# Two narrow projections with the weight columns, not the tokens, as TensorE's stationary operand

## The diff under test

For each narrow projection the operands change places: a tile of `narrow_w` (128 features x 48 or 16 columns) is the stationary operand, and the 256 tokens of `act_high` or `act_low` move. The result, 48 or 16 rows of 256 tokens, is copied from PSUM to SBUF, by ScalarE for the gates and by VectorE for the time steps, and two transposes per projection bring it back to tokens on partitions, after the first half tile of the next group. The sigmoid moves from half tile 0 to 1 and reads both token tiles at once, and two waits for `small_copied` move to later places.

```diff
@@ -282,6 +282,8 @@
         square_places = [big[:, D + N * n:D + N * (n + 1)] for n in range(4)] + [places[:, N * n:N * (n + 1)] for n in range(4)]
         scale_diagonal = logits2[:, 0, 0:T].rearrange("p (i t) -> p i t", i=TT)
         squares = big[:, 0:D]
+        gate_rows = places[:, 0:T]
+        dt_rows = logits2[:, 1, 0:T]
         norm2_rows, norm3_rows, norm4_rows = o1, o2, o2
 
 
@@ -341,6 +343,8 @@
         tables_done = sem("tables_done")
         tables_copied = sem("tables_copied")
         narrow_split = sem("narrow_split")
+        narrow_done = sem("narrow_done")
+        narrow_copied = sem("narrow_copied")
         small_done = sem("small_done")
         small_copied = sem("small_copied")
         cmp_pe = sem("cmp_pe")
@@ -735,13 +739,30 @@
                         m = pe.transpose(bank[:, 4 + b % 4, P * j:P * j + P], qk2[:, i, at:at + P], ident[:, :])
                     m.then_inc(turned, 1)
 
+            def narrow_product(at, width):
+
+                for kt in range(KT):
+                    m = mm3(bank[0:width, at, 0:T], parts(narrow_w, slice(None), slice(width * kt, width * (kt + 1))),
+                            parts((act_high, act_low), slice(None), kt, slice(None)), kt == 0, kt == KT - 1)
+                m.then_inc(narrow_done, 1)
+
+            def turn_narrow(n, at, width, src):
+
+                pe.wait_ge(narrow_copied, n)
+                for t in range(TT):
+                    m = pe.transpose(bank[:, at, width * t:width * (t + 1)], src[0:width, P * t:P * t + P], ident[0:width, 0:width])
+                m.then_inc(small_done, 1)
+
             def scan_step(step):
 
-                if step in (1, 3):
+                if step == 0:
+                    turn_narrow(2, 7, SSM_HEADS, dt_rows)
+                elif step in (1, 3):
                     n = step // 2
                     pe.wait_ge(xbc_silu, n + 1)
                     pe.wait_ge(turned_read, READ0[4])
-                    pe.wait_ge(small_copied, 2)
+                    if n == 1:
+                        pe.wait_ge(small_copied, 2)
                     for i in range(TT):
                         for j in range(4):
                             m = pe.transpose(bank[:, 4 + 2 * n + i, P * j:P * j + P], xbc[:, 4 * n + j, P * i:P * i + P], ident[:, :])
@@ -872,10 +893,11 @@
 
             def compress(p):
 
-                if p in (1, 2):
+                if p == 0:
+                    turn_narrow(1, 5, GATES, gate_rows)
+                elif p in (1, 2):
                     v = p - 1
                     pe.wait_ge(cmp_dve, 2)
-                    pe.wait_ge(small_copied, 1)
                     for l in range(CMP_LEN):
                         m = mm(bank[0:2 * CMP_PAD, 6 + v, 0:P], cmp_in[:, v, l, :, :].rearrange("p g c -> p (g c)"),
                                cmp_w1[:, v, l, :], start=l == 0, stop=l == CMP_LEN - 1)
@@ -889,6 +911,7 @@
                     m.then_inc(cmp_pe, 1)
                 elif p == 6:
                     pe.wait_ge(cmp_dve, 5)
+                    pe.wait_ge(small_copied, 1)
                     for g in range(2):
                         m = mm(bank[DH * g:DH * g + DH, 4, 0:CMP_PAD], cmp_w2[:, 0, :], cmp_hid[:, g, 0, :])
                     for g in range(2):
@@ -944,11 +967,7 @@
                                 parts(w, every, k, slice(P, N)), first, last)
                 m.then_inc(half_used[h[0]], 1)
             pe.wait_ge(narrow_split, 2)
-            for t in range(TT):
-                for kt in range(KT):
-                    m = mm3(bank[:, 5 + t, 0:GATES], parts(acts, every, kt, slice(P * t, P * t + P)),
-                            parts(narrow_w, every, slice(GATES * kt, GATES * kt + GATES)), kt == 0, kt == KT - 1)
-            m.then_inc(small_done, 1)
+            narrow_product(7, GATES)
 
 
             product_group("w_in_t", 2, between=compress)
@@ -1090,11 +1109,7 @@
                 product_group("w_in_2_t", g)
             pe.wait_ge(narrow_split, 4)
             pe.wait_ge(turned_read, READ0[4])
-            for t in range(TT):
-                for kt in range(KT):
-                    m = mm3(bank[:, 6 + t, 0:SSM_HEADS], parts(acts, every, kt, slice(P * t, P * t + P)),
-                            parts(narrow_w, every, slice(SSM_HEADS * kt, SSM_HEADS * (kt + 1))), kt == 0, kt == KT - 1)
-            m.then_inc(small_done, 1)
+            narrow_product(6, SSM_HEADS)
             for g in range(3, 11):
                 if g == 8:
                     pe.wait_ge(turned_read, READ0[5])
@@ -1770,6 +1785,9 @@
 
             def front_step(step):
 
+                if step == 0:
+                    dve.wait_ge(narrow_done, 2)
+                    dve.tensor_copy(dt_rows[0:SSM_HEADS, :], bank[0:SSM_HEADS, 6, 0:T]).then_inc(narrow_copied, 1)
                 if -16 <= step < -12 or -8 <= step < -4 or 0 <= step < 4:
                     n = (step + 16) // 8
                     convolve(4 * n, step % 8)
@@ -1777,7 +1795,7 @@
                     dve.wait_ge(small_done, 2)
                     for t in range(TT):
                         cols = slice(SSM_HEADS * t, SSM_HEADS * (t + 1))
-                        m = dve.scalar_tensor_tensor(dt_tmp[:, 0, cols], bank[:, 6 + t, 0:SSM_HEADS], stat[:, 14 + t:15 + t],
+                        m = dve.scalar_tensor_tensor(dt_tmp[:, 0, cols], bank[:, 7, cols], stat[:, 14 + t:15 + t],
                                                      rows[:, 1, :], ALU.mult, ALU.add)
                     m.then_inc(small_copied, 1)
                     dve.wait_ge(small_copied, 2)
@@ -2147,10 +2165,11 @@
             for p in range(QUAD):
                 split_high(half("w_in_t", p + LOOKAHEAD, 2))
                 if p == 0:
+                    act.wait_ge(narrow_done, 1)
+                    act.activation(gate_rows[0:GATES, :], bank[0:GATES, 7, 0:T], ACT.Copy).then_inc(narrow_copied, 1)
+                elif p == 1:
                     act.wait_ge(small_done, 1)
-                    for t in range(TT):
-                        m = act.activation(gate1[:, t, :, :].rearrange("p h b -> p (h b)"), bank[:, 5 + t, 0:GATES], ACT.Sigmoid)
-                    m.then_inc(small_copied, 1)
+                    act.activation(gate1.rearrange("p i h b -> p (i h b)"), bank[:, 5, 0:TT * GATES], ACT.Sigmoid).then_inc(small_copied, 1)
                 elif p == 3:
                     act.wait_ge(cmp_pe, 1)
                     act.activation(cmp_hid_rows[0:2 * CMP_PAD, :, :], bank[0:2 * CMP_PAD, 6:8, 0:P], ACT.Gelu_apprx_tanh
```

## The computation

```python
# block 1: NSA_GATE_W = 48 of PROJ_WIDTH columns
(q_a, kc, vc, ks, vs, kw, vw, gate_a, q_b, k_b, v_b) = jnp.split(xn @ w_in, offs, axis=-1)
gate_a = jax.nn.sigmoid(gate_a).reshape(B, S, GA, NSA_HPG, 3)
...
# block 2: the last SSM_HEADS = 16 of IN_COLS columns of xn @ w_in_2 are the time steps dt
```

## Baseline

| what | before |
|---|---|
| time, median of 3 (lowest to highest) | 3246.22 us (3239.74 to 3250.47) |
| the profiled execution: its own time, its span | 3253.51 us, 3251.7 us |
| TensorE matmul busy (PE) | 3164.2 us, 97% |
| TensorE weight load busy (PEld) | 2898.6 us, 89% |
| VectorE busy (DVE) | 1944.8 us, 60% |
| ScalarE busy (ACT) | 1494.5 us, 46% |
| chain that ended last | PE 89%, DVE 5%, ACT 2%, DMA 2%, issue 2% |
| mean granted clock of TensorE | 0.982 of full speed |

### One profiled run, no edit

One profiled execution on the slowest core, in us unless ns is written; L12 is line 12 of the kernel. 1 busy time (PEld: TensorE's weight loads), 2 busy tenths in 40 slices (PEclk: granted clock), 3 DMA queues, 4 the chain that ended last, 5 costly groups with the idle time before them and its releaser, 6 DMA issues.

```text
span 3251.7 us, 52640 instructions
## 1 busy us (share of the span) xinstructions
PE 3164.2 (97%) x20546; PEld 2898.6 (89%) x20546; DVE 1944.8 (60%) x2679; ACT 1494.5 (46%) x2001; POOL 13.9 (0%) x27
## 2 busy tenths in 40 slices
PE   7999989999999999999999999999999999998999
PEld 7988779999999999988888888897788999998887
DVE  4356657974666665455555555666566666666444
ACT  3244443444555554444444444534455555554333
POOL 1000000000000000000000000000000000000000
PEclk9889999999999999999999999989999999999999
DMA  7322344555555666666666666443445555554554
GB/s 249 102 78 104 118 153 159 189 202 204 185 216 190 226 222 238 225 239 237 244 237 243 237 245 238 170 143 142 156 168 182 182 181 182 181 187 161 183 195 177
DMA packets 132893, 615.16 MB, mean 189 GB/s; under 512 B 12157, under 2 KB 49230, under 8 KB 66992
## 3 DMA queue, kind: packets, MB, share of 16 engines
q1 hardware_dynamic: 126176, 583.05, 50.9%
q10 hardware_dynamic: 5296, 21.93, 2.2%
q0 software_dynamic: 1328, 8.89, 0.7%
HBM read 578.13 MB, written 36.49 MB: 189 GB/s over the span
## 4 chain that ended last, share of the span: by engine, by line
PE 89%; DVE 5%; ACT 2%; DMA 2%; issue 2%; ACTq 0%; DVEq 0%; SPq 0%
PE bank L591 88%; DMA raw<-in_experts_u_t 1%; DVE low L1165 1%; ACT high L2029 1%; PE bank L820 1%; PE bank L681 0%; DVE big L1539 0%; DVE big L1542 0%; DVE big L1544 0%; DMA resid<-in_x 0%; DVE big L1496 0%; ACT big L2055 0%; ACT big L2098 0%; DVE big L1274 0%; DVE big L1440 0%
## 5 line engine op out<-in xcount | busy, mean ns | idle before, releaser
L1165 DVE TENSOR_TENSOR low<-raw,high 128x1024 fp32r<-128x1024 f32 x1008 | 1227.5, 1224 | 1184.3 <-ACT high L2029 1180.4
L2029 ACT ACTIVATE high<-raw 128x1024 fp32r<-128x1024 f32 x1008 | 1059.9, 1058 | 1319.0 <-PE bank L591 1093.7
L591 PE MATMUL bank<-act_high,high 128*128 128x256 f32 x4240 | 1220.4, 288 | 25.5 <-DVE low L1165 13.3
L591 PE MATMUL bank<-act_low,high 128*128 128x256 f32 x4240 | 1207.9, 285 | 0.0
L591 PE MATMUL bank<-act_high,low 128*128 128x256 f32 x4240 | 1207.8, 285 | 0.0
L591 PEld LDWEIGHTS bank<-act_high,high 128*128 128x128 f32 x4240 | 821.8, 194 | 30.6 <-DVE low L1165 14.7
L591 PEld LDWEIGHTS bank<-act_low,high 128*128 128x128 f32 x4240 | 821.9, 194 | 1.0 <-issue 1.0
L591 PEld LDWEIGHTS bank<-act_high,low 128*128 128x128 f32 x4240 | 821.3, 194 | 0.0
L591 PE MATMUL bank<-high,weighed_high 128*128 128x512 f32 x1024 | 399.1, 390 | 2.1 <-DVE weighed_low L1594 2.1
L591 PE MATMUL bank<-high,weighed_low 128*128 128x512 f32 x1024 | 399.0, 390 | 0.0
L591 PE MATMUL bank<-low,weighed_high 128*128 128x512 f32 x1024 | 398.9, 390 | 0.0
(11 more groups left out here) (267 smaller groups left out, 2270.9 us busy)
## 6 DMA issues: line engine op xcount, KB each, us to landing
raw<-in_experts_u_t SPq DMA_DIRECT2D x128, 1024.0 KB, 5.1
raw<-in_experts_v_t SPq DMA_DIRECT2D x128, 1024.0 KB, 4.8
raw<-in_w_up_t SPq DMA_DIRECT2D x88, 1024.0 KB, 4.8
raw<-in_w_in_t SPq DMA_DIRECT2D x68, 1024.0 KB, 4.8
raw<-in_w_down_t SPq DMA_DIRECT2D x44, 1024.0 KB, 4.8
raw<-in_w_out_t SPq DMA_DIRECT2D x32, 1024.0 KB, 4.8
raw<-in_peer_wq_t SPq DMA_DIRECT2D x16, 1024.0 KB, 4.8
hidden_dram<-big SPq DMA_DIRECT2D x64, 256.0 KB, 5.4
```

The lines of the kernel that those rows point to most:

```text
L591: return pe.matmul(out_, lhs_t, rhs, start=start, stop=stop, skip_group_check=True)
L1165: dve.tensor_tensor(low[b][:, :], raw[r][:, HALF * which:HALF * (which + 1)], as_f32(high[b][:, :]), ALU.subtract).then_inc(low_ready[b], 1)
L2029: act.activation(high[b][:, :], raw[r][:, HALF * which:HALF * (which + 1)], ACT.Copy).then_inc(high_ready[b], 1)
```

## A guess before measuring

The prediction took TensorE to bound the kernel around both narrow blocks. Its terms, 12.1 + 10.1 for the blocks, 4.6 for the clock behind them, less 0.8 for turning back, gave 26.0 us: 3246.2 to 3220 us, range 3211 to 3231.

## Timing with the edit

Change in run time: -1.1%.

| what | before | after |
|---|---|---|
| time, median (lowest to highest), 4 runs each | 3248.34 us (3239.74 to 3250.92) | 3212.12 us (3208.76 to 3215.49) |
| ratio after / before, 95% interval | | 0.9894 (0.9878 to 0.9911) |
| span of the profiled execution | 3251.7 us | 3212.3 us |
| mean granted clock of TensorE | 0.982 | 0.990 |

A forecast was written before the change was run, and what follows sets the result against it.

The forecast's parts named there:

- Where the change acts, TensorE bounds: Around both narrow products TensorE has no idle time and sets the end; the chain gives it 89% of the span.
- 5.9 us for each block, at the pace of the neighbours: Each narrow block becomes 48 products at 0.123 us, giving back 12.1 us at the gates and 10.1 at the time steps.
- No fall of the clock with so few stationary columns: In the new blocks the clock holds, as in 7.17 us of products with 32 stationary columns at granted clock 1.00.
- the rival of 3229 us: In the new blocks the clock still falls, losing about 9 us of the gain again; no separate chance given.
- The rival to slower: Narrow stationary operand runs at 0.224 us per 128 columns: 21.5 us per block, 3255 us; chance of slower 0.02.
- 2.3 us lost to the clock behind each block: The first half tile behind the gates gets back 2.3 us; the same assumed behind the time steps, 4.6 us together.
- 0.4 us per block to turn the result back to tokens on partitions: Two short transposes and a copy added per block, the copies hidden behind a half tile; 0.8 us in all.
- No idle time around the products: Around both narrow blocks TensorE never waits; the other engines and the weight stream are ahead of it.
- The step that failed: nothing else would change: Behind the blocks nothing is held by a transfer, so nearly all of the 26.0 us is kept in the kernel's time.

## Afterwards

### Why the prediction was right, and where its sum fell short

The prediction was 3220 us, 26.0 us gained, in a range of 3211 to 3231; the kernel takes 3212.12, 36.2 us gained, 1.1 us inside the range. The direction held, and so did one of the reasons, the fall of the clock. Why the old products are slow at full clock too was not in the prediction, which went by the pace of the neighbours. The sum was too small, and one of its steps failed, the one that took nearly all else for unchanged.

**The main cause.** Each of the two narrow projections was a block of 96 products. With 128 tokens as the stationary operand each product took 0.111 us at full clock for only 48 or 16 moving columns, the pace of a load of 128 columns, and the unbroken run of them dropped TensorE from 2.4 to 1.2 GHz for most of the block and some 5 us behind it (granted clock 0.56 over the 22 us around the gates). With the weights as the stationary operand the blocks take 5.50 and 5.44 us instead of 17.96 and 16.03, with the granted clock at 1.00. In the traces this and what hangs on it are worth 28.9 us, and 25.9 in a second pair of traces, where the fall around the old gates was shorter. The part of the clock was isolated by keeping the old products and laying them in pieces between wide ones: no fall, the kernel 20.2 us faster, and in the traces 17.7 us less at these two places. What remains of the 28.9, 11.2 us, is mainly the products themselves (96 x 0.111 = 10.7 us per block against 5.5, 5.2 us each) and a wait of 1.5 us. That the load sets the old pace is argued from two things: 96 products with the weights stationary and 128 tokens moving took 0.060 us each, so the number of products isn't the price, and the recorded loads grow by 0.88 ns per column. At half clock the old product cost 0.213 us.

The Trainium skill, in "TensorE: Matmul & The Clock Gate", section "LDWEIGHTS (loading the stationary operand)", says that a load's time goes by its columns, P / 1.2 ns. For 128 columns that is an estimate of 0.107 us from that page; the old products' pace of 0.111 us is near it and the growth of 0.88 ns per column near its 0.83, but a single load of 128 columns is recorded at 0.192 us.

**Where the change acts, TensorE bounds.** Right: putting the change into the gates alone gave 17.1 us and into the time steps alone 14.9, and around each block the traces of before and after differ by what TensorE's rows there lost (14.3 and 14.6 us).

**5.9 us for each block, at the pace of the neighbours, 128 stationary and 256 moving columns.** Nearly: 5.50 and 5.44 us, 0.115 and 0.113 us per product instead of the 0.123 taken from a half tile. The two sizes together were 0.9 us off. The step rests in part on luck: a load of 128 columns and 256 moving columns are worth nearly the same (0.111 and 0.115 us), so the neighbours' pace gave the right size without saying which of the two sets it. Halving the products is not what helps: with the tokens cut in two, 96 products of 128 moving columns took 5.73 us.

**No fall of the clock with so few stationary columns.** Right for blocks of this length, and the rival of 3229 us, a clock that still falls, at a price of 9 us that was not worked out, is out: the granted clock is 1.00 over both blocks. A longer run of the new products was not tried. The rival to slower, a pace of 0.224 us per 128 moving columns as in a run of products with 32 stationary columns, is out too: 128 columns took 0.060 us. It was taken from another kind of product as well: the 32 products of that run have operands that are not split in high and low parts, and the trace records them as 64 matmuls in 7.17 us, 0.112 us each.

**2.3 us lost to the clock behind each block.** Right for the first (5.22 to 2.97 us for the 24 wide products behind it). For the second it was an estimate from the first; the 24 wide products behind it took 9.90 us with a wait of 1.47 us, so 8.43 us, before and, without the two transposes, 5.70 after, so 2.7 us.

**0.4 us per block to turn the result back to tokens on partitions.** Too much: the copies were ready in time and the two transposes moved the next product by 0.25 and 0.23 us.

**No idle time around the products.** Not so behind the time steps: TensorE stood for 1.47 us ahead of the scan's first transposes, until VectorE had read the time steps. This went, and the sum had no term for it. It went because the change moves that wait to later transposes, not because of the operands: VectorE now reads the time steps at 2143.42 us, when these transposes, from 2142.53 us, are under way, and with the old products woven between wide ones, where the time steps are also early but the wait is in its old place, it was still 1.71 us. The old products with the wait moved alone were not run. With these corrections the sum comes to the 28.9 us of the two places.

**The step that failed: nothing else would change.** The prediction took the difference of the blocks for that of the whole kernel. The medians differ by 36.2 us and the two spans first compared by 39.4, 10.5 us more than the blocks. Of this, 9.4 us lie in the attention stage, in work that the change doesn't touch: from ScalarE's 33rd split of a weight half tile to its 57th (the splits have the same order in both kernels) the trace of before takes 185.9 us and that of after 176.5, at a granted clock of 0.86 and 0.93. A second trace of the unedited kernel before takes 175.1 us for the same work. Its span is 17.5 us shorter than the first's, and only 19.3 us longer than that of a second trace of the change, which is 6.6 us less than the 25.9 us its blocks are worth. So what lies outside the blocks was 10.5 us for the change in one pair and 6.6 us against it in the other, and the first trace, on which the whole prediction rested, was a dear one (its own time of 3253.51 us lies above all other runs of that kernel). That the time lies just inside the range owes more to the range's width than to the sum. Whether a part of the 7.3 us that the medians have beyond 28.9 us comes from the change, through the gate block's fall making later ones likelier, stays open; 28.9 us is also the lower end of the measured interval.

### What to carry to other kernels

When one operand of a matmul is narrow on its free side, make it the stationary one. For the split operands here a product's pace fits the larger of its load and its moving columns: 48 stationary and 256 moving columns took 0.115 us, 48 and 128 took 0.060, while 128 and 48 took 0.111. It is no rule for all products: those with 32 stationary and 128 moving columns, whose operands aren't split, took 0.112 us for each recorded matmul. Turning the small result back cost a quarter of a microsecond for two transposes, as the copy hid behind other products. Where the orientation must stay, break a long run of short products up between wide ones; here that alone kept the clock and made the kernel 20.2 us faster, against 36.2 us for the change. Before a sum is built on one trace, compare its time with the other runs: here the same work of a stage far away took 10.8 us more in one execution of the unedited kernel than in another, at a granted clock of 0.86 against 0.94, nearly a third of what the change is worth.

### What the runs showed of the hardware that was not expected

The clock fell while TensorE had no idle time at all: with the time steps in the old orientation it was busy for 19.00 of 19.00 us at a granted clock of 0.57. The Trainium skill, in "TensorE: Matmul & The Clock Gate", section "Why this matters for your kernels", advises against idle gaps between bursts of matmuls to avoid such drops. Here the drop came without a gap, so keeping the engine busy was not enough.

The same unedited kernel had spans of 3251.7 and 3234.2 us, 17.5 us apart. Three places hold all of it: 3.5 us had gone before the gate block began (82.13 against 78.63 us), 3.2 us lie in the gate block with what follows it (33.24 against 30.03 us), and 10.8 us in the attention stage, where the same work took 185.9 and 175.1 us at a granted clock of 0.86 and 0.94.
